# Cutting the last 4 MB of a weight stream into nine pieces, in place of the last 6 MB into thirteen

## The diff under test

Two constants. The tail covers two places of the ring in place of three, and its pieces are those of the list below; the third place from the end becomes an ordinary load of 4096 columns. In KB, the tail before was 1024, 1024, 768, 512, 768, 512, 384, 384, 256, 128, 128, 128, 128, and after is 1024, 1024, 768, 512, 256, 128, 128, 128, 128. The last five pieces are the same ones at the same columns. The rule of issue, the matmuls and the bytes are unchanged.

```diff
-TAIL_UNITS = 3
+TAIL_UNITS = 2
 TAIL_BEGIN = END - TAIL_UNITS * UNIT
@@
 TAIL = LOAD_AT.index(TAIL_BEGIN)
-TAIL_PIECES = (2048, 2048, 1536, 1024, 1536, 1024, 768, 768, 512, 256, 256, 256, 256)
+TAIL_PIECES = (2048, 2048, 1536, 1024, 512, 256, 256, 256, 256)
 TAIL_AT = [TAIL_BEGIN + sum(TAIL_PIECES[:n]) for n in range(len(TAIL_PIECES) + 1)]
 STORES_AFTER = len(TAIL_PIECES) - 6
```

## The computation

```python
for l in range(DEPTH):                                   # DEPTH = 2
    x = x + 0.5 * swiglu(rmsnorm(x, norm_g[l, 0]), ffn_w_in[l, 0], ffn_w_out[l, 0])
    h = rmsnorm(x, norm_g[l, 1])
    if l % 2 == 0:
        m, ha, hb = conv_heads_mixer(h, ...)             # convolution heads
    else:
        m, hp = pool_mixer(h, ...)                       # windows 2, 4, 8, 16
    x = x + m
    x = x + 0.5 * swiglu(rmsnorm(x, norm_g[l, 2]), ffn_w_in[l, 1], ffn_w_out[l, 1])
y = rmsnorm(x, final_norm_g)

def swiglu(h, w_in, w_out):
    gate, up = jnp.split(h @ w_in, 2, axis=-1)
    return (jax.nn.silu(gate) * up) @ w_out
```

## The kernel as it stood

| | before |
|---|---|
| time, median of 3 | 468.38 us (468.24 to 469.29) |
| the profiled execution | 469.65 us |
| its span, slowest of 8 cores | 467.8 us (463.5 to 467.8) |
| PE busy | 373.0 us, 80% |
| DMA share of the chain that ended last | 97% |
| DMA bytes, mean rate | 155.82 MB, 333 GB/s |

### Its profile

The page is one execution under the profiler, slowest core; times in us unless marked ns, Lnnn a source line. Parts: engine busy times, 40 slices in busy tenths (PEclk is TensorE's granted clock), DMA queues, the critical chain, the costliest instruction groups (busy, mean ns, idle before and its releaser), DMA issues.

```text
span 467.8 us, 5871 instructions; the slowest of 8 cores (463.5 to 467.8 us)
## 1 busy us (share of the span) xinstructions
PE 373.0 (80%) x2338; PEld 187.3 (40%) x2338; DVE 62.3 (13%) x199; ACT 67.7 (14%) x179; POOL 15.9 (3%) x28
## 2 busy tenths in 40 slices
PE   0997979999996798998887687757876689658785
PEld 0932325899993343333222222213322433223344
DVE  1300101101048931000000100000000310000001
ACT  2100101200075442011110010000200120000201
POOL 1000000000014500000000000000000000000000
PEclk9999999999997979999988799898889789998999
DMA  7999999999999999999999999999999999999995
GB/s 227 322 336 339 339 325 344 331 340 339 332 340 347 340 340 341 340 343 338 346 346 336 353 332 336 332 349 340 340 346 343 352 338 338 347 352 341 336 325 190
DMA packets 12770, 155.82 MB, mean 333 GB/s; under 512 B 1484, under 2 KB 2380, under 8 KB 3400
## 3 DMA queue, kind: packets, MB, share of 16 engines
q1 hardware_dynamic: 12384, 155.08, 97.2%
q10 hardware_dynamic: 360, 0.37, 0.3%
HBM read 154.86 MB, written 0.59 MB: 332 GB/s over the span
## 4 chain that ended last, share of the span: by engine, by line
DMA 97%; PE 1%; issue 1%; ACT 0%; SPq 0%; DVE 0%; ACTq 0%; DVEq 0%
DMA begin_sb<-stream 97%; PE psum L931 1%; SPq L425 0%; ACT begin_sb L661 0%; ACT x_room_sb L656 0%; SPq L427 0%; PE psum L942 0%; PE psum L938 0%; ACT rms_sb L603 0%; DVE r_sb L1148 0%; DVEq L1147 0%; ACTq L660 0%; ACTq L602 0%; ACTq L655 0%; SPq L440 0%
## 5 line engine op out<-in xcount | busy, mean ns | idle before, releaser
L772 PE MATMUL psum<-begin_sb,norm_room_sb 128*64 128x512 f32 (+2 forms) x640 | 146.5, 606 | 36.6 <-DMA begin_sb<-stream 29.8
L772 PEld LDWEIGHTS psum<-begin_sb,norm_room_sb 128*64 128x64 f32 x640 | 50.6, 148 | 122.8 <-issue 120.0
L717 PE MATMUL psum<-begin_sb,norm_room_sb 128*32 128x512 f32 (+1 forms) x576 | 53.8, 522 | 6.9 <-DMA begin_sb<-stream 6.9
L772 PE MATMUL psum<-begin_sb,hidden_room_sb 128*64 128x512 f32 x176 | 46.3, 669 | 14.1 <-DMA begin_sb<-stream 14.1
L744 PE MATMUL psum<-hidden_room_sb,begin_sb 128*128 128x96 f32 x352 | 39.7, 275 | 0.0
L744 PEld LDWEIGHTS psum<-hidden_room_sb,begin_sb 128*128 128x128 f32 x352 | 39.5, 192 | 0.4 <-issue 0.4
L717 PEld LDWEIGHTS psum<-begin_sb,norm_room_sb 128*32 128x32 f32 x576 | 20.6, 110 | 38.7 <-issue 36.1
L772 PEld LDWEIGHTS psum<-begin_sb,hidden_room_sb 128*64 128x64 f32 x176 | 14.9, 151 | 43.5 <-issue 43.5
L1165 DVE SCALAR_TENSOR_TENSOR begin_sb<-psum,r_sb,norm_room_sb 128x512 f32<-128x512 f32 (+1 forms) x9 | 6.4, 706 | 153.4 <-PE psum L772 119.0
L931 PE MATMUL psum<-begin_sb,hidden_room_sb 128*64 128x128 f32 (+2 forms) x182 | 22.0, 378 | 5.5 <-DMA begin_sb<-stream 5.3
L692 PE MATMUL psum<-x_room_sb,begin_sb 128*128 128x96 f32 x96 | 13.3, 301 | 11.3 <-DVE x_room_sb L991 11.3
(11 more groups left out here) (113 smaller groups left out, 140.8 us busy)
## 6 DMA issues: line engine op xcount, KB each, us to landing
begin_sb<-stream SPq DMA_DIRECT2D x70, 2048.0 KB, 12.2
begin_sb<-stream SPq DMA_DIRECT2D x2, 1024.0 KB, 10.6
begin_sb<-first SPq DMA_DIRECT2D x1, 1632.0 KB, 9.1
begin_sb<-stream SPq DMA_DIRECT2D x2, 768.0 KB, 9.0
begin_sb<-stream SPq DMA_DIRECT2D x2, 512.0 KB, 8.5
begin_sb<-stream SPq DMA_DIRECT2D x2, 384.0 KB, 7.8
begin_sb<-stream SPq DMA_DIRECT2D x4, 128.0 KB, 6.4
begin_sb<-stream SPq DMA_DIRECT2D x1, 256.0 KB, 6.9
```

What stands on the lines that cost most here:

```text
L717: mm = pe.matmul(psum[s * GROUP:(s + 1) * GROUP, EARLY_BANK[t] + g, 0:2 * width], xn[:, k, g * GROUP:(g + 1) * GROUP], weights(c, at + 2 * ...
L772: mm = pe.matmul(psum[half_rows(h), b, 0:rhs[h].shape[-1]], lhs[h], rhs[h], start=start, stop=stop)
```

## Measured

The edit cost 0.61% of the run time.

| | before | after |
|---|---|---|
| median of 6 runs each | 469.29 us (468.24 to 470.25) | 471.98 us (471.10 to 472.78) |
| ratio | | 1.0061, 95% interval 1.0042 to 1.0079 |
| the profiled execution | 469.65 us | 472.78 us |
| its span, all cores | 463.5 to 467.8 us | 465.3 to 470.9 us |
| PE busy, slowest core | 373.0 us | 379.4 us |

A forecast was written before the change was run, and what follows sets the result against it. The prediction took the stream of weights to bound the kernel. It summed 468.4 + 0.45 (TensorE ending later) - 0.15 (fewer transfers) = 468.7 us, with a range of 467.7 to 469.6.

The forecast's parts named there:

- TensorE's path: End of the stream: followed piece by piece against the landing weights, TensorE ends 0.3 to 0.6 us later, say 0.45.
- the coarser pieces: Last pieces of the stream: coarser hand-over starts the RIGHT matmuls about 0.5 us later, a debt not paid off by the end.
- one constant rate: End of the stream: TensorE reckoned at 1.07 ns a column against 1.5 for the DMA.
- the transfers that were saved: Last 6 MB of the stream: four pieces fewer give back at most about 0.3 us, expected 0.1 to 0.2.
- TensorE's own rate in RIGHT: RIGHT matmuls from column 6656: TensorE needs 1.00 to 1.07 ns a column, less than the DMA's 1.5.
- The strongest way to a slower end: Kernel end: TensorE falls a whole piece behind, DMA gives nothing back; 1 us or more later, to 469.5 us.

## Afterwards

### Why the prediction was wrong

- **The main cause: the one 2 MB load ahead of the last 4 MB makes TensorE wait idle for up to 4 us, its clock falls to 1.2 GHz behind that wait on most cores, and those cores don't catch the stream again.** The changed kernel took 471.98 us against 469.29 before (+0.61%), and +0.41% in a second comparison. With ten matmuls that nobody reads in the wait (2.50 us of work, same transfers, same hand-over) no core fell to half clock and the time was that of the kernel before: ratio 1.0002 (0.9986 to 1.0019). With only that load cut in two pieces it was 1.0002 too (0.9988 to 1.0017). With the last 4 MB cut finely again and the load left whole, it was 1.0040 (1.0024 to 1.0057).
- **The step that failed: TensorE's path was followed only through the last 4 MB, and the 2 MB load ahead of them was put at nothing, without a reason.** The prediction counted columns from 6 MB before the end and reckoned that the coarser pieces start the last matmuls (RIGHT, from column 6656) 0.5 us later, so that TensorE ends 0.3 to 0.6 us later (0.45 in the sum), at one constant rate. The load that it passed over changed in two ways: 4096 columns land at once in place of 2048 and 2048, and the wait for them moved from the matmul at column 0 to the start of its chunk, 1024 columns earlier. In the code this is `landed(c)`, which takes whole chunks, against `last_columns`, which takes pieces. TensorE stood idle 2.41 to 4.14 us there, where on core 0 before it had gone through without a stop. The change was forecast at +0.3 us and measured at +2.7. The other 0.9 us between the 468.7 predicted and the 471.98 measured is the kernel before itself, 469.29 in this comparison and 468.38 in the three runs that the prediction started from.
- **The term that was missing: the clock.** At full clock the late hand-over would about have fitted. From column -1024 there are 7680 columns of LEFT, 5632 of RIGHT and two statistics steps; one core that kept its clock behind such a wait (in the kernel before with the late wait alone) did them in 12.58 us. The 8192 columns still to land need about as long: ahead of the tail, the changed kernel's chain took 11.69 to 12.50 us for two loads. With the wait filled with work the cores took 13.37 us in the mean, and half of them waited for data again on the way. With a stretch at half clock and none at 0.81 most cores took 14.15 to 14.3 us, and some up to 15.4 us, and all of that lies at the end of the kernel. The Trainium skill, TensorE: Matmul & The Clock Gate, section "What's actually happening", says that "the default state is throttled, and activity releases the throttle". The traces agree for most cores: in the changed kernel all eight showed 0.50 at the end of the idle wait or right behind it in the first trace and six in the second, each then rose again once it had been busy, and none of the eight fell where the wait was filled with work. Some cores kept their clock through such a wait all the same.
- **Right in itself: the small pieces behind it matter little.** The prediction had the coarser pieces cost 0.3 to 0.6 us and the transfers that were saved give 0.1 to 0.2 us back. With the nine pieces kept and only the load ahead cut in two, the ratio was 1.0002 with 0.17% (0.8 us) as its upper end. So these terms are small, and whether they are the sizes given can't be read from it.
- **A term that was mis-sized: TensorE's own rate in RIGHT.** The prediction took 1.00 to 1.07 ns a column, the upper end from 56 records (3584 columns) in 3.83 us, and called them nearly free of waits. In the changed kernel, with all data there and clock 1.00, the same 56 records took 3.28 us, 0.92 ns a column. So some 0.5 us of the 3.83 was not TensorE's work; on core 0 of the kernel before, the trace shows a wait of 0.16 us for a piece inside the same records.
- **The strongest way to a slower end, as the prediction named it**, was TensorE falling a whole piece behind, by 1 us or more, at 469.5 us. TensorE behind was the right place; what put it there, and the size, were not foreseen, and the predicted range (467.7 to 469.6) ended below the 471.98.
- **What stays open.** The late wait alone, put into the kernel before with all its thirteen pieces, lost 0.15% (0.01 to 0.29), less than the changed kernel's 0.41% (0.23 to 0.58) in the same comparison, though the profiled executions show much the same waits and the same 14.2 and 14.1 us behind them. Over all timed runs the mean span of the eight cores grew by 0.76 us with the late wait alone and by 1.10 us in the changed kernel, each good to 0.4 us, so on the mean core the late wait carries most of the loss. The time is that of the slowest core, and that one grew by 0.6 and by 1.7 us. Why the slowest core lies further out in the changed kernel (2.3 us above the mean, against 1.6 with the late wait alone) isn't shown: it can be a core on which a late landing and the half clock meet, and one trace per kernel doesn't show how often. The filler matmuls weren't tried in the kernel before, so whether they would bring something there too isn't known. In the first trace of the changed kernel four cores were also held at 0.81, and there the same stretch took 16.1 to 17.3 us; whether the change had a part in that wasn't tried.

### What to carry to other kernels

In a kernel that a stream bounds, the engine behind it can't make up at the end what it falls behind there. In this one the size of the last large load and the place of its wait set both how much work was left when the data landed and how long the engine had stood idle. When merging transfers, look at which wait now guards them, and follow the compute engine from there to the end at either clock, not only over the pieces that were edited. If such a wait can't be shortened, filling it with matmuls that nobody reads is worth a try: here no loss was left that could be told from nothing (at most 0.19%).

### What the runs showed of the hardware that was not expected

- An idle wait of 3 us doesn't always bring the clock down: with the late wait put alone into the kernel before, one core idled 3.59 us and kept its clock (76 records in 8.44 us), while in the changed kernel with the wait moved to the first matmul that reads the load, a wait of 2.11 us was followed by half clock (70 records in 9.47 us) and one of 3.31 us was not (7.89 us). The length of one wait alone doesn't tell.
- The drop costs about 1.7 us where TensorE sets the pace (14.28 against 12.58 us for the same 13312 columns, both with the late wait alone), from some 3.4 us at a granted clock of 0.50.
- A core that is at half clock already arrives later at the next wait, idles less and can come out ahead: in the second trace of the changed kernel core 0 did 16 records in 4.42 us in place of 2.80, idled 1.58 us at the next wait, kept its full clock behind it, and had the shortest span of the eight, 464.7 us. This is one core of one trace.
